# Two hybrid blocks of two layers each: the in-projections as three fp32r products, with hT kept in two parts

## What was changed

- All in-projection panels but the first three, and the one with the narrow columns, get a second slot and are split: the step "panel" rounds on ScalarE and subtracts on VectorE, and takes the place of "out" in ORDER. Eleven panels a layer are multiplied by mm3, three fp32r products for one float32 product.
- hT is split as well: its rounded part goes to mixT, and what is left is written over hT once the first three panels and the narrow products have read it. TensorE waits for this before the fourth panel.
- The narrow products (8 or 4 columns) each get a bank of their own for each tile of tokens and are written one by one between the wide products of the first three panels.
- As mixT is now in use until the last projection is done, the mixers' results wait for the last panel (c_kvr) or, in the second block, go to other buffers. The ORDER lists are written anew. The part c_kr of the first block is projected as 96 columns from row 0 instead of 32 columns at row 64.

The core of the diff (the second block's lists and its project function are changed in the same way):

```diff
+    def round_lower_half(self, t):
+
+        tokens = slice(t * P, (t + 1) * P)
+        self.nc.vector.tensor_copy(self.rounded(self.mixT[:, 0:4, tokens]), self.hT[:, 0:4, tokens])
+
+    def split_h_in(self, dve, event, t, read):
+
+        V, rounded, tokens = self.nc.vector, self.rounded, slice(t * P, (t + 1) * P)
+        hi, h = self.mixT[:, :, tokens], self.hT[:, :, tokens]
+        dve.wait_ge(*read)
+        dve.drain()
+        V.tensor_tensor(rounded(h[:, 0:4]), h[:, 0:4], as_float32(rounded(hi[:, 0:4])), ALU.subtract)
+        dve.wait_ge(self.sems["upper_rounded"], NT * event + t + 1)
+        V.tensor_tensor(rounded(h[:, 4:8]), h[:, 4:8], as_float32(rounded(hi[:, 4:8])), ALU.subtract)
+        dve.drain().then_inc(self.sems["h_split"], 1)
...
-    return panels + with_parts(late)
+    return panels[:FIRST + 1] + with_parts(panels[FIRST + 1:] + late)
...
-        ("c_kvr", "in9", [(0, P, 0, 2064), (64, 32, 1, 2192)]),
+        ("c_kvr", "in9", [(0, P, 0, 2064), (0, 96, 1, 2128)]),
...
+    PANELS = [f"in{i}" for i in IN1_ORDER[FIRST + 1:]] + [f"out{i}" for i in range(4)]
...
-            in:8 D in:9 D in A:2 D in D in A:2 D in D A in D:2 A:2 in D out A D in A D A in D:2 out A in out A D in A D
-            A D in D A D A out B A D mix D B D B D C B:2 out D B C D B:3 C D B D B D B C D B:2 D B C B:2 early C early:2
-            rest C:2 rest mix early C:2 late C rest:2 late"""),
+            in:3 panel in:2 panel:2 in:3 D in panel:2 in:4 panel:2 in:3 D in panel in A:2 D in D A panel in A D panel in
+            D in A D:2 A:2 panel in D panel A D in A D A in D:2 panel A in panel D A in A D A D in D A D A panel A B:2
...
-        def project_rows(n, tokens):
+        def project_rows(n, tokens, beside=iter(())):
 
             name, panel, parts = IN_USES[n]
             w = ring.wait(pe, panel)
@@ -920,46 +940,56 @@
                 for k in range(KT):
                     last = mm(b[row0:row0 + m, half * T + tokens.start:half * T + tokens.stop], w[:, k, c0 - base:c0 - base + m],
                               hT[:, k, tokens], k == 0, k == KT - 1)
+                    if k % 2 or len(parts) == 1:
+                        next(beside, None)
+            if n == FIRST - 1:
+                for _ in beside:
+                    pass
             return last
 
-        def project_first(n):
+        def project_first(n, beside=iter(())):
 
             psum.claim(pe, IN_USES[n][0])
-            project_rows(n, slice(0, P))
+            project_rows(n, slice(0, P), beside)
+
+        def project_ba(t):
+
+            w = ring.wait(pe, "in13")
+            b = psum.claim(pe, f"d_ba{t}")
+            for k in range(KT):
+                last = mm(b[:, 0:8], hT[:, k, t * P:(t + 1) * P], w[:, k, 0:8], k == 0, k == KT - 1)
+                if k < KT - 1:
+                    yield
+            last.then_inc(psum.full_of(f"d_ba{t}"), 1)
 
         def project():
-            held = None
-            for n, (name, panel, parts) in enumerate(IN_USES):
-                if name == "d_z":
-                    used.append(ring.freed(held))
-                    w = ring.wait(pe, "in13")
-                    b = psum.claim(pe, "d_ba")
-                    for t in range(NT):
-                        for k in range(KT):
-                            last = mm(b[:, 8 * t:8 * t + 8], hT[:, k, t * P:(t + 1) * P], w[:, k, 0:8], k == 0, k == KT - 1)
-                    last.then_inc(psum.full_of("d_ba"), 1)
-                    held = "in13"
-                if panel != held:
-                    if held:
-                        used.append(ring.freed(held))
-                    held = panel
-                    w = ring.wait(pe, panel)
-                    base = IN1[int(panel[2:])][0]
-                if n < FIRST:
-                    project_rows(n, slice(P, T)).then_inc(psum.full_of(name), 1)
-                    yield
-                    yield
-                    continue
+            read = []
+            for n in range(FIRST):
+                used.extend(read)
+                last = project_rows(n, slice(P, T), project_ba(1) if n == FIRST - 1 else iter(()))
+                last.then_inc(psum.full_of(IN_USES[n][0]), 1)
+                read = [ring.freed(IN_USES[n][1])]
+                if n == FIRST - 1:
+                    read.append(ring.freed("in13"))
+                yield
+                yield
+            pe.wait_ge(kit.sems["h_split"], NT * (2 * layer + 1))
+            h = (rounded(mixT), rounded(hT))
+            for name, panel, parts in IN_USES[FIRST:]:
+                w = kit.split_panel(pe, ring, panel)
+                base = IN1[int(panel[2:])][0]
                 b = psum.claim(pe, name)
+                used.extend(read)
                 for row0, m, half, c0 in parts:
                     for k in range(KT):
-                        last = mm(b[row0:row0 + m, half * T:(half + 1) * T], w[:, k, c0 - base:c0 - base + m],
-                                  hT[:, k, :], k == 0, k == KT - 1)
+                        last = mm3(b[row0:row0 + m, half * T:(half + 1) * T], [a[:, k, c0 - base:c0 - base + m] for a in w],
+                                   [a[:, k, :] for a in h], k == 0, k == KT - 1)
                     if len(parts) == 2 and not half:
                         yield
                 last.then_inc(psum.full_of(name), 1)
-                yield
-            used.append(ring.freed(held))
+                read = [ring.freed(panel), ring.freed(panel + "_hi")]
+                yield
+            used.extend(read)
...
-        project_first(2)
+        project_first(2, project_ba(0))
...
-        def split_out():
-
-            for i in range(4):
-                round_weights(f"out{i}")
+        def split_panels():
+
+            for name in PANELS:
+                round_weights(name)
...
+    PANELS = [f"in{i}" for i in IN2_ORDER[FIRST + 1:]] + [f"out{i}" for i in range(4)]
...
+        def project_small(t):
+
+            b = psum.claim(pe, f"small{t}")
+            for panel, c0, at, width in (("in5", P, 0, IDX_HEADS), ("in9", 0, IDX_HEADS, 4)):
+                w = ring.wait(pe, panel)
+                for k in range(KT):
+                    last = mm(b[:, at:at + width], hT[:, k, t * P:(t + 1) * P], w[:, k, c0:c0 + width], k == 0, k == KT - 1)
+                    if panel == "in5" or k < KT - 1:
+                        yield
+            last.then_inc(psum.full_of(f"small{t}"), 1)
...
             dve.wait_ge(*due("o_rstd", squared[g.name]))
             V.tensor_tensor(g.oT, g.oT, g.rs, ALU.mult)
+            dve.wait_ge(*psum.filled("c_kvr"))
             dve.drain()
```

More of the change, by code:

```diff
@@ L514 @@
        (2064, 2224), (2224, 2480), (2480, 2736), (2736, 2992), (2992, 3000), (3000, 3256)]
+FIRST = 3
 IN1_ORDER = [10, 11, 12, 13, 14, 0, 3, 7, 1, 2, 4, 5, 6, 8, 9]
@@ L1295, in mix_late @@
                 yield
-        emit(ORDER["PE"], {"in": project(), "A": gla(G["A"], 0), "B": gla(G["B"], 1), "C": mla(), "D": gdn(), "out": iter(range(5)), "mix": iter(range(2)),
+        emit(ORDER["PE"], {"in": project(), "A": gla(G["A"], 0), "B": gla(G["B"], 1), "C": mla(), "D": gdn(), "panel": iter(range(len(PANELS) + 1)), "mix": iter(range(2)),
                      "early": mix_early(), "rest": mix_rest(), "late": mix_late()})
@@ L1314, in tensor @@
         kit.normed_transposes(pe, psum, "hT1", 2 * layer + 1, 0)
-        pe.wait_ge(kit.sems["h_split"], NT * layer + 1)
+        pe.wait_ge(kit.sems["h_split"], NT * (2 * layer + 1) + 1)
         for half in range(2):
@@ L1323, in tensor @@
         psum.let_go(mixed[2:4])
-        pe.wait_ge(kit.sems["h_split"], NT * layer + 2)
+        pe.wait_ge(kit.sems["h_split"], NT * (2 * layer + 1) + 2)
         for j in range(FT):
@@ L1544, in scalar @@
         emit(ORDER["ACT"], {"in": project(), "A": gla(G["A"], 0, step), "B": gla(G["B"], 1, step), "C": mla(), "D": gdn(step),
-                     "out": split_out(), "mix": iter(range(2)), "early": iter(range(4)), "rest": iter(range(4)), "late": iter(range(2))})
+                     "panel": split_panels(), "mix": iter(range(2)), "early": iter(range(4)), "rest": iter(range(4)), "late": iter(range(2))})
         kit.exp_and_ln()
@@ L1690, in project @@
                 yield
-            dve.wait_ge(*psum.filled("d_ba"))
-            V.tensor_copy(zb, shaped(psum.bank("d_ba")[:, 0:16], NT, 8)).then_inc(*psum.freed("d_ba"))
+            for t in range(NT):
+                dve.wait_ge(*psum.filled(f"d_ba{t}"))
+                V.tensor_copy(zb[:, t, :], psum.bank(f"d_ba{t}")[:, 0:8]).then_inc(*psum.freed(f"d_ba{t}"))
             dve.drain()
@@ L1925, in gdn, with split_panels @@
             yield
-        def split_out():
-            for i in range(4):
+        def split_panels():
+            for name in PANELS:
                 yield
-                subtract_rounded(f"out{i}")
+                subtract_rounded(name)
             yield
@@ L1939, in split_mix, with split_h_in @@
```

(105 more changed lines are left out.)

52 lines of the change are left out of this document (21 added, 31 removed).

## What the kernel has to compute

```python
def first_block(x, w_in, w_out, ...):
    for l in range(DEPTH):                       # DEPTH = 2
        h = rms_norm(x, pre_mix_g[l])
        z = h @ w_in[l]
        (a_q, a_f, a_i, a_g, b_q, b_k, b_v, b_code, b_g,
         c_q, c_kv, c_kr, d_q, d_k, d_v, d_beta, d_a, d_z) = split_columns(z)
        o_a = hgrn2_mixer(...)
        o_b = gla_mixer(...)
        o_c = mla_mixer(...)
        o_d = gdn_mixer(...)
        mix = jnp.concatenate([o_a, o_b, o_c, o_d], axis=-1).astype(h.dtype) @ w_out[l]
        x = x + rms_norm(mix, post_mix_g[l])
        h = rms_norm(x, pre_ffn_g[l])
        y = conv_glu_ffn(h, ffn_w_gate[l], ffn_w_up[l], ffn_conv_w[l], ffn_w_down[l])
        x = x + rms_norm(y, post_ffn_g[l])

def hybrid_layer(x, p_i, ...):                   # second block, twice
    h = rmsnorm(x, g_pre_mix)
    proj = h @ w_in
    (a_q, a_k, a_v, a_iq, a_ik, a_iw, b_q, b_k, b_v, b_f,
     c_q, c_k, c_v, d_q, d_k, d_v) = jnp.split(proj, points, axis=-1)
    ... # sparse, forgetting, differential and sliding-window attention
    x = x + rmsnorm(mix @ w_out, g_post_mix)
    h = rmsnorm(x, g_pre_mlp)
    m = jnp.square(jax.nn.relu(h @ w_up)) @ w_down
    x = x + rmsnorm(m, g_post_mlp)
    x = x + jax.nn.sigmoid(x @ w_ple_gate) * (p_i @ w_ple_proj)
```

## The kernel as it stood

| | us |
|---|---|
| median of three runs | 1789.83 |
| lowest and highest | 1784.72, 1791.12 |
| the profiled execution, its time and its span | 1791.07, 1789.3 |
| TensorE busy in the span | 1701.4 (95%) |
| VectorE busy | 988.2 (55%) |
| ScalarE busy | 695.9 (39%) |
| TensorE on the chain that ended last | 85% |

### Profiler output for the unedited kernel

One profiled execution on the slowest core, in us unless ns is written; L12 is line 12 of the kernel. 1 busy time (PEld: TensorE's weight loads), 2 busy tenths in 40 slices (PEclk: granted clock), 3 DMA queues, 4 the chain that ended last, 5 costly groups with the idle time before them and its releaser, 6 DMA issues.

```text
span 1789.3 us, 28590 instructions
## 1 busy us (share of the span) xinstructions
PE 1701.4 (95%) x11708; PEld 1485.1 (83%) x11708; DVE 988.2 (55%) x1519; ACT 695.9 (39%) x1147; POOL 0.2 (0%) x4
## 2 busy tenths in 40 slices
PE   7999889999999989999999999899999999899998
PEld 7877569998898756899978777899889877799887
DVE  3255655776334565577742576566452365656545
ACT  2224244444303332544441235555353025545434
POOL 0000000000000000000000000000000000000000
PEclk9999898999999989899999899899999989989999
DMA  9310023555741100265665312355557411336552
GB/s 338 89 48 25 1 82 118 177 187 195 224 134 48 49 1 25 89 213 183 203 198 171 95 48 70 96 185 191 200 167 205 132 48 47 115 117 189 190 200 97
DMA packets 186306, 232.17 MB, mean 130 GB/s; under 512 B 22560, under 2 KB 161600, under 8 KB 186048
## 3 DMA queue, kind: packets, MB, share of 16 engines
q1 hardware_dynamic: 186176, 230.34, 40.2%
HBM read 229.28 MB, written 1.05 MB: 129 GB/s over the span
## 4 chain that ended last, share of the span: by engine, by line
PE 85%; DVE 7%; ACT 3%; DVEq 2%; issue 1%; DMA 1%; ACTq 1%; SPq 0%
PE banks L419 85%; DVE all_ring_rounded L2713 1%; DVE all_work L2817 1%; DMA all_ring<-in_w_ple_gate 1%; ACT all_ring_rounded L2532 1%; DVE all_ring_rounded L1591 1%; DVEq L2816 1%; PE banks L2214 0%; DVE all_rest L2886 0%; ACT all_rest L345 0%; DVE all_work L2779 0%; DVE all_work L2801 0%; PE banks L911 0%; DMA all_rest<-in_const 0%; DVE x_state L384 0%
## 5 line engine op out<-in xcount | busy, mean ns | idle before, releaser
L419 PE MATMUL banks<-all_mix_rounded,all_ring_rounded 128*128 128x256 f32 (+1 forms) x2624 | 489.2, 289 | 10.9 <-DVEq L415 10.9
L419 PEld LDWEIGHTS banks<-all_mix_rounded,all_ring_rounded 128*128 128x128 f32 x2624 | 423.0, 198 | 14.0 <-DVEq L415 11.7
L419 PE MATMUL banks<-all_ring_rounded,all_work_rounded 128*128 128x512 f32 (+1 forms) x1728 | 426.7, 384 | 6.9 <-DVE all_ring_rounded L2713 3.5
L419 PEld LDWEIGHTS banks<-all_ring_rounded,all_work_rounded 128*128 128x128 f32 x1728 | 324.3, 189 | 71.9 <-DVEq L2734 4.1
L419 PE MATMUL banks<-all_work_rounded,all_ring_rounded 128*128 128x256 f32 (+1 forms) x1312 | 377.9, 288 | 0.0
L419 PE MATMUL banks<-all_work,all_ring 128*128 128x256 f32 (+3 forms) x1856 | 350.7, 351 | 11.6 <-DVEq L404 6.0
L419 PEld LDWEIGHTS banks<-all_work,all_ring 128*128 128x128 f32 (+2 forms) x1856 | 303.0, 196 | 56.9 <-issue 14.1
L2713 DVE TENSOR_TENSOR all_ring_rounded<-all_ring,all_ring_rounded 128x2048 fp32r<-128x2048 f32 x82 | 187.7, 2292 | 140.7 <-ACT all_ring_rounded L2532 139.5
L419 PEld LDWEIGHTS banks<-all_work_rounded,all_ring_rounded 128*128 128x128 f32 x1312 | 259.9, 198 | 0.1
L1591 DVE TENSOR_TENSOR all_ring_rounded<-all_ring,all_ring_rounded 128x2048 fp32r<-128x2048 f32 x74 | 169.4, 2291 | 85.9 <-ACT all_ring_rounded L1349 85.2
L419 PE MATMUL banks<-all_work 64*64 64x64 f32 (+10 forms) x2080 | 174.7, 274 | 25.5 <-ACTq L1524 6.0
(11 more groups left out here) (256 smaller groups left out, 1263.5 us busy)
## 6 DMA issues: line engine op xcount, KB each, us to landing
all_ring<-in_w_in SPq DMA_DIRECT2D x48, 1024.0 KB, 6.2
all_ring<-in_w_mlp_up SPq DMA_DIRECT2D x32, 1024.0 KB, 5.3
all_ring<-in_w_mlp_down SPq DMA_DIRECT2D x32, 1024.0 KB, 4.8
all_ring<-in_ffn_w_gate SPq DMA_DIRECT2D x22, 1024.0 KB, 5.4
all_ring<-in_ffn_w_up SPq DMA_DIRECT2D x22, 1024.0 KB, 5.6
all_ring<-in_ffn_w_down SPq DMA_DIRECT2D x22, 1024.0 KB, 4.9
all_ring<-in_w_out SPq DMA_DIRECT2D x16, 512.0 KB, 4.2
all_ring<-in_w_out SPq DMA_DIRECT2D x8, 1024.0 KB, 5.1
```

What stands on the lines that cost most here:

```text
L419: ins = self.nc.tensor.matmul(out, lhsT, rhs, start=start, stop=stop)
```

## Expected

The prediction took TensorE to be the bound at the start of each layer, where the change acts. It summed 1790 - 52 - 4 + 12 + 8 = 1754 us, 8 times in 10 between 1736 and 1779.

## Timing with the edit

The kernel needs nearly the same time, 0.48% less.

The changed kernel takes 1780.47 us, the median of four runs (1777.90 to 1781.74), against 1789.53 us before (1784.72 to 1791.12). The ratio is 0.9952, with a 95% interval of 0.9930 to 0.9974: about 9 us faster. The forecast was 1754 us, 36 us faster, in a range of 1736 to 1779, so the gain has its sign and a quarter of its size. At 0.48% it also lies just short of the 0.5% above which the forecast had put 0.86 of its chances, in the band that it had given 0.06.

A forecast was written before the change was run, and what follows sets the result against it.

The forecast's parts named there:

- That TensorE bounds the in-projection, and that fewer TensorE microseconds shorten it: At the start of each of the four layers TensorE is the bound, 49.40 us busy in a 50 us window.
- 75 ns saved on each product of 256 columns, 52 us in all: In-projection panels: three fp32r instructions (358 ns) replace two float32 ones (433 ns); 688 products save 52 us of TensorE.
- 12 us of waits between panels and mixer steps: Gated mixers' steps at times wait behind the panels' added rounds and subtractions on ScalarE and VectorE, adding 12 us.
- both keep up on average: Per panel, ScalarE's 1.90 us round and VectorE's 2.29 us subtraction fit within TensorE's 5.7 us of triples.
- 8 us for the wait on the split hT: Once a layer TensorE waits about 2 us until the second token tile is split, adding 8 us in all.
- 4 us from narrow products between wide ones: The 8-column instructions, 15.4 us of TensorE work, partly hide between wide products, saving an estimated 4 us.
- The rival, that the mixers' chains set the stage: Where projections and mixers overlap, chains not TensorE bound; the 52 us return, ending about 1805 us; chance of slower 0.08.
- the forecast's even split over four layers: The change acts at the start of each of four layers, with 11 panels a layer turned into triples.

## Looking back

### Why the prediction had the sign right and the size wrong

The main cause, outright: in the first block VectorE reaches the subtraction of the second split panel too late, and TensorE starves for 8.1 us in one layer and 9.6 us in the other, and then works on at half clock. With two subtractions put earlier in VectorE's list and two convolutions drawn ahead of the second half of hT's split, the same work took 1760.25 us instead of 1780.47 us. These 20 us are most of the 26 us by which the forecast missed.

By the terms of the forecast: it took 52 + 4 us off TensorE's work, which fell by 46.3 us, and put 12 + 8 us of waits on, where TensorE's idle time grew by 37.0 us. The 17 us too little of waiting are about the two waits together (17.7 us). The sign came out right because the second block, where no wait for a subtraction was longer than 3.3 us, kept most of its gain.

- **That TensorE bounds the in-projection, and that fewer TensorE microseconds shorten it**: right, and shown from both sides. In the second block the stages lost 11.7 and 13.9 us of TensorE work and became 6.5 and 9.7 us shorter. In the first block, once the two waits were gone, the point at which the second tile leaves the first layer's mixers came at 263.3 us, against 273.3 us before and 274.9 us in the changed kernel.
- **75 ns saved on each product of 256 columns, 52 us in all**: nearly right, 7 us too much. Read from windows in which nothing else ran, the float32 products of the kernel before came at 48 instructions in 10 us at full clock. That is 417 ns for the two of a product, and the fp32r ones, at 85 or 86 in 10 us, take 351 ns for three. The saving is 66 ns a product, 45 us for 688. The 216 ns that the prediction took for one float32 instruction came from a stretch that other instructions break up, where the busy time also holds the end of each group (16 of them in a row took 3.62 us, 226 ns each). The measured fall of TensorE's busy time was 46.3 us, although more of it was at half clock. The Trainium skill, in "FP8 and Floating Point Precision", TensorE Precision Notes, says that true float32 takes four passes through the array; an estimate from that page is 4 x 256 columns at 2.4 GHz, 427 ns, and the trace's 417 ns agrees to 2%.
- **12 us of waits between panels and mixer steps**: this is the step that failed. It was taken as an average effect of load: 5.7 us of triples a panel on TensorE against 1.90 us of rounding on ScalarE and 2.29 us of subtraction on VectorE, so that "both keep up on average", with the mixers' steps waiting behind the panels. The wait that counted was the other way round, a panel behind mixer steps. The load was no cause, as VectorE's 1095 us are the same in the kernel of 1780 us and in that of 1760 us. What counts is the place of one subtraction in a strictly ordered list: behind a wait of 8.73 us and three convolutions (13.2 us), while the panel lay rounded since 31.8 us. The two waits alone are 17.7 us. Of the 37.0 us by which TensorE's idle time grew, 23.3 us lie in the first block's mixer stages, 9.3 us in those of the second and 4.4 us in the MLPs.
- **What a wait costs beyond itself**: missing in the sum. After the 8.1 us wait the granted clock was at half (1.2 GHz) for about 6 us of products, seen as 60 matmuls in 10 us at a mean clock of 0.69 against 86 at 1.00 with the wait removed. Over the span the granted clock fell from 0.961 to 0.957; (1 - 0.957) x 1780.0 less (1 - 0.961) x 1789.3 is 6.8 us, an upper bound for the full-speed work lost, since some of the half clock fell on idle time. The Trainium skill, in "TensorE: Matmul & The Clock Gate", Part 1, says that the array's default state is the throttled one and that activity releases it; by that rule an idle TensorE loses speed as well as time, and the trace agrees, with 0.69 behind the wait.
- **8 us for the wait on the split hT** (2 us a layer): too high. It was 1.5 us in each layer of the first block, and no wait of that name is in the list for the second.
- **4 us from narrow products between wide ones**: not refuted, and only in part measured. In the first layer the rest of the first three panels, with the narrow products, took 18.6 us before (25.57 to 44.16 us) and 17.9 us after (25.20 to 43.13 us), 0.7 us less. The mean granted clock from 40 to 50 us was 0.66 before and 0.83 after, 3.4 us less at half clock, an estimated 1.7 us of full-speed work, though that clock was 1.00 in another run with the same steps up to there, so this share is not firm. The other layers were not taken apart.
- **The rival, that the mixers' chains set the stage, with VectorE's 25 us more a layer in front of their steps, and the kernel ends at 1805 us**: did not happen. The stage became shorter as soon as TensorE was fed, and the rest of its waits in the stage stayed as they were to 0.2 us, in both layers. The changed kernel looked like this rival, with TensorE's work gone and the stage as long as ever, but the cause was a wait in front of the stage's busy part.
- **What lies outside the sum**: the first block's new TensorE list has one step less behind the first tile's last products, so the wait for the norm went from 0.6 to 2.0 us a layer. With the step put back it was 0.6 us again, and the MLPs were 1.5 and 1.3 us shorter. In the second block TensorE's idle time in the two stages grew by 5.2 and 4.1 us. New there are waits for softmax results (5.0 and 5.5 us), and those for panel subtractions came to 3.3 and 4.4 us, from none and 1.1 us; in return the waits for the forget gate's steps, 4.4 and 4.9 us before, are down to 1.1 us each. No run took these apart.

Open: with the first block left as before and only the second changed, the kernel took 1766.47 us, 22 us less than before. Of the 25.4 us between the two profiled spans, 18.3 us lie in the second block's mixer stages, but 6.0 us in the first block, whose program is unchanged and where TensorE did the same work in less busy time. So the amounts ascribed to single stages of one execution are good to a few microseconds, no better. And with the repaired list the change of the first block is worth only some 6 us over leaving that block alone (1760.25 against 1766.47 us), well short of the half of the gain that the forecast's even split over four layers implies.

### What to carry to other kernels

When work is moved to an engine that has room, ask of the first items, not of the average: for each panel, when is its input there, what stands ahead of it in the helper's strict order, and when does the bounding engine run out. Here 1.90 us on ScalarE and 2.29 us on VectorE for every 5.7 us on TensorE were enough on average, and one item at the wrong place took back the whole gain of a block. If a change takes busy time off the bounding engine and the stage keeps its length, list that engine's waits stage by stage in both traces before blaming a longer chain, and take each wait with the half-clock stretch that follows it.

### What the runs showed of the hardware that was not expected

TensorE can be busy without a break and still be held at half clock for over 10 us. Behind the first mixer stage of the changed kernel, with each row 10 us of the windows view (busy, matmuls, granted clock, DMA):

```profile
261.81:271.81 10.00, 5.29 (x34) 0.96 0.67 210
271.81:281.81 10.00, 10.00 (x48) 0.50 0.00 1
281.81:291.81 10.00, 10.00 (x80) 0.86 0.01 2
```

It was idle for 4.7 of the first 10 us, then busy for all of the next 20 us, but the clock was 0.50 and then 0.86: 48 matmuls, then 80, against 90 in the 10 us behind them. The slow stretch lags behind the idle time that came before it, so its cost shows in rows where no wait is to be seen.
